# Compression sums of a two-block kernel, moved from one to four 32-column groups of the array, with the hidden layer's gelu read from PSUM

## The chip, the cores and the metric

The kernel runs on one core of a Trainium2 chip. The metric is the device time of one execution in microseconds, as the median of several runs. Five engines work from queues of their own and wait for each other by semaphores: TensorE (PE, matrix products), ScalarE (ACT), VectorE (DVE), GpSimd (POOL) and SyncE (SP), whose queue starts nearly all loads from memory.

## The reference

Two transformer blocks in fp32 over 256 tokens of width 1024. The first has four swiglu layers, a short convolution and a differential attention. The second, in which the change lies, has one projection `w_in` of 5400 columns whose parts feed an HGRN2 mixer and a sparse attention, and then two branches, `w_out` and a feed-forward layer. Of the sparse attention this is the part that matters:

```
def compress(tok, pe, w1, w2):
    blocks = tok[:, blk_idx] + pe[None, None, :, None, :]
    flat = blocks.transpose(0, 1, 3, 2, 4).reshape(bsz, n_cmp, G, CMP_LEN * HD)
    return (jax.nn.gelu(flat @ w1) @ w2).transpose(0, 2, 1, 3)

kc = compress(kc_tok, pe_k, w1_k, w2_k)
vc = compress(vc_tok, pe_v, w1_v, w2_v)
```

With 256 tokens there are 15 blocks of 32 tokens in each of 2 groups, so `flat` has 30 rows of 32 x 64 = 2048 numbers, `w1` is 2048 x 256 and `w2` 256 x 64. The keys `kc` and the values `vc` go through it once each.

## The kernel before

Everything stays on the chip between stages; weights come from memory. Weights pass through four slots: `raw` (as loaded, 8 KB a partition), and for most of them `whi` and `wlo`, a high part that ACT rounds off (L1431) and a low rest that DVE subtracts (L2005). A large product is then three fast ones: high by high, low by high, high by low (L527 to L529). A slot's `raw` may be loaded again when `lo_done` of its entry is counted, which DVE's subtraction does. PE, ACT and DVE each run a list of steps that is written out by hand (`pe_mixers`, `act_mixers`, `dve_mixers`); SP loads the entries of one stream in their order. Nothing is reordered by a planner: an engine that waits holds back all that stands behind in its list.

The change lies in the mixers. There PE alternates between pieces of the `w_in` product (`win(g, part)`, four parts for a group of 512 columns, into the two PSUM banks `GU`) and the attention units 0 to 7. For unit u, `scores(u)` (L1144, L1148) fills two banks of `DD`, DVE takes the maxima (L2529), ACT the exponentials `exps(u)` (L1821), PE turns the result in `probs_t(u, c)` (L564) into bank c of `TB`, ACT copies it out in `probs(u, c)` (L1830), PE multiplies it with the values in `values(u)` (L1166 to L1168), and DVE reads that in `outputs(u)`. The two banks of `TB` serve all transposes in turn: who writes a bank next waits for `t_used` of what stood in it, and the order in each bank is the lists `MIX0` and `MIX1`.

Between units 3 and 5 stand the compression sums, which use weights as loaded, in plain fp32, with no split. `compress(i, half)` (L1178) multiplies the 30 rows of blocks (stationary, from `ff_k` or `ff_v`) with `w1` (moving, 256 columns) over 8 of the 16 slices of 128 inputs, and counts `lo_done` of its slot, so SP may load it again: with `w_in`'s group 9 (slots 2 and 3) and group 10. In the records each fp32 product is two instructions. The 30 x 256 sums lie in partitions 0 to 29 of bank i of `GU`. ACT applies gelu to them (`gelu(i)`, L1836) into `gel`, PE turns that in two pieces of 30 x 128 (`hidden_fill(i)`, L564), ACT copies the keys' turned hidden layer to `g1k` (`hidden_copy`, L1840), DVE the values' to `g1x`, four times beside each other (`hidden_copies`, L2559). Then `keys_of_blocks` (L1191) and `values_of_blocks` (L1200) multiply with `w2`, and ACT spreads the keys in `kc_block_copy` (L1847). The first piece of `win(9)` writes `GU` again and therefore waits for `gelu_ready`.

A pair of products elsewhere in the mixers matters for the prediction. `ho_products` adds, for each of four heads, a 128-column product (L1118) and then products with 64 stationary columns (L1123) to one half of the same bank's partitions: for the first 128 tokens one such product, to partitions 64 to 127, and for the second 128 tokens two, to partitions 0 to 63 and to 64 to 127, with different moving data.

Of the kernel before, what the change touches and what calls it, by code (L numbers as in the profile page):

```python
# [27 lines left out]
P = 128  # L28
# [3 lines left out]
S = TT * P  # L32
# [159 lines left out]
def two_blocks(nc, a, out, stop=None):  # L192
    ctx = ExitStack()
    with ctx:
        def sb(name, shape, dt=F32):
            return ctx.enter_context(nc.sbuf_tensor(name, shape, dt))

        def sem(name):
            return ctx.enter_context(nc.semaphore(name))
# [26 lines left out]
        rs = sb("rs", [P, 40])  # L226
        r8 = sb("r8", [P, TT])
        nhalf = sb("nhalf", [P, 16])
        GU = ctx.enter_context(nc.psum_tensor("GU", [P, 2, 512], F32))
        DD = ctx.enter_context(nc.psum_tensor("DD", [P, 4, 512], F32))  # L230
        TB = ctx.enter_context(nc.psum_tensor("TB", [P, 2, 512], F32))
# [30 lines left out]
        def view(buf, e):  # L262
            return buf[:, 0:e.kt * e.cols].rearrange("p (k n) -> p k n", k=e.kt)
# [28 lines left out]
        def P3(lo, n, base=0, width=N_IN):  # L292

            return proj[:, base:base + TT * width].rearrange("p (t n) -> p t n", t=TT)[:, :, lo:lo + n]
# [112 lines left out]
        pflat = psc[:, :, :].rearrange("p b n -> p (b n)")  # L407
        csc, pc, pcT = pflat[:, 0:240], pflat[:, 240:480], pflat[0:120, 480:736]
        merged = tmp[:, :, :]
        o4, gel = P3(C_V, 256), P3(C_V + 256, S)[0:2 * NCMP, :, :]  # L410
        gate_cols = P3(C_GATE, 24)

        def qT2(j, lo_, n_):
# [11 lines left out]
        def win_at(g):  # L425

            return seg["w_in"] + 2 * g if g < 9 else seg["w_in_end"] + 2 * (g - 9)
# [9 lines left out]
        attn_ready, am_ready, kv_ready, st_ready = (sem(x_) for x_ in ("attn_ready", "am_ready", "kv_ready", "st_ready"))  # L437
        ho_ready, ho_copied, hss_ready, hr_ready, ya_ready = (sem(x_) for x_ in ("ho_ready", "ho_copied", "hss_ready", "hr_ready", "ya_ready"))
        red_ready, trig_ready, rope_ready, ffk_ready = (sem(x_) for x_ in ("red_ready", "trig_ready", "rope_ready", "ffk_ready"))
        gelu_ready, cmp_ready, kcT_ready, vbd_ready = (sem(x_) for x_ in ("gelu_ready", "cmp_ready", "kcT_ready", "vbd_ready"))  # L440
        csc_ready, cmx_ready, cexp_ready, pc_ready = (sem(x_) for x_ in ("csc_ready", "cmx_ready", "cexp_ready", "pc_ready"))
        oc_ready, yb_ready = sem("oc_ready"), sem("yb_ready")
        UNITS = 8
# [77 lines left out]
        def _(pe):  # L521
# [36 lines left out]
            def bank_transposes(bank, blocks, rows=P):  # L558

                if n.t[bank]:  # L560
                    pe.wait_ge(t_used[bank], n.t[bank])
                for c, src in blocks:
                    r, m = src.shape[0], src.free_size()
                    mm = pe.transpose(TB[0:m, bank, c:c + r], src, ident[0:r, 0:r])  # L564
                mm.then_inc(t_ready[bank], 1)
                n.t[bank] += 1
# [479 lines left out]
            def pe_mixers():  # L1046
# [110 lines left out]
                def values(u):  # L1157

                    b, vals = u % 2, unit(u)[4]
                    for c in range(2):  # L1160
                        pe.wait_ge(t_used[c], spot(base, f"T{u}{c}"))
                    pe.wait_ge(t_used[b], n.t[b])
                    for i in range(2):
                        lo_ = 3 * P * i
                        o0, o1 = (slice((2 * i + q) * 64, (2 * i + q) * 64 + 64) for q in range(2))
                        pe.matmul(TB[:, b, o0], at[:, b, lo_:lo_ + P], vals[:, 0, :], start=True, stop=True)  # L1166
                        pe.matmul(TB[:, b, o1], at[:, b, lo_ + P:lo_ + 2 * P], vals[:, 0, :], start=True, stop=False)
                        mm = pe.matmul(TB[:, b, o1], at[:, b, lo_ + 2 * P:lo_ + 3 * P], vals[:, 1, :], start=False, stop=True)  # L1168
                    mm.then_inc(t_ready[b], 1)
                    n.t[b] += 1  # L1170

                def compress(i, half):

                    e, f_ = ent[seg["cmp"] + 2 * i + half], (ff_k, ff_v)[i]
                    pe.wait_ge(loaded[e.slot], 32 * (e.raw_before + 1))
                    pe.wait_ge(ffk_ready, i + 1)
                    for k in range(8 * half, 8 * half + 8):
                        mm = pe.matmul(GU[0:2 * NCMP, i, 0:256], f_[:, k, :, :].rearrange("p g c -> p (g c)"),  # L1178
                                       view(raw[e.slot], e)[:, k % 8, :], start=(k == 0), stop=(k == 15))
                    mm.then_inc(lo_done[e.slot], 1)  # L1180

                def hidden_fill(i):

                    pe.wait_ge(gelu_ready, i + 1)
                    bank_transposes(i, [(32 * hh, gel[:, i, hh * P:(hh + 1) * P]) for hh in range(2)])

                def keys_of_blocks():

# [107 lines left out]
                scores(4)  # L1296
                probs_t(3, 1)
                compress(1, 0)
                hidden_fill(0)
                compress(1, 1)  # L1300
                values(3)
                scores(5)
                pe.wait_ge(gelu_ready, 2)
                win(9, "a0")
                hidden_fill(1)
                scores(6)
                probs_t(4, 0)
                win(9, "a1")
# [112 lines left out]
        def _(act):  # L1421
# [11 lines left out]
            def split_to(i):  # L1433
                while n.next < min(i, len(ent)):
                    split(ent[n.next])
                    n.next += 1
# [295 lines left out]
            def act_mixers():  # L1732
# [96 lines left out]
                    act.wait_ge(t_ready[c], spot(base, f"T{u}{c}"))  # L1829
                    nc.scalar.activation(at[:, u % 2, 3 * P * c:3 * P * (c + 1)], TB[:, c, 0:3 * P], ACT.Copy).then_inc(t_used[c], 1)  # L1830

                def gelu(i):

                    e = ent[seg["cmp"] + 2 * i + 1]
                    act.wait_ge(lo_done[e.slot], e.raw_before + 1)
                    nc.scalar.activation(gel[:, i, :], GU[0:2 * NCMP, i, 0:S], ACT.Gelu_apprx_tanh).then_inc(gelu_ready, 1)  # L1836

                def hidden_copy():
                    act.wait_ge(t_ready[0], spot(base, "gtk"))
                    nc.scalar.activation(g1k, TB[:, 0, 0:64].rearrange("p (h n) -> p h n", h=2)[:, :, 0:30], ACT.Copy)\  # L1840
                        .then_inc(t_used[0], 1)

                def kc_block_copy():
                    act.wait_ge(t_ready[0], spot(base, "W2"))
# [49 lines left out]
                exps(3)  # L1894
                probs(2, 1)
                probs(3, 0)
                gelu(0)
                split_to(win_at(9) + 1)
                probs(3, 1)
                split_to(win_at(9) + 1 + 1)  # L1900
                gelu(1)
                exps(4)
                split_to(win_at(10) + 1)
                hidden_copy()
                split_to(win_at(10) + 1 + 1)
                exps(5)
                probs(4, 0)
                kc_block_copy()
                split_to(seg["branch"] + 0 + 1)
# [81 lines left out]
        def _(dve):  # L1991
# [198 lines left out]
            def dve_setup():  # L2190

                dve.wait_ge(cols_ready, 2)
                nc.vector.tensor_scalar(gsub, col2[:, R_SUB:R_SUB + 1], 1.0 - LAMBDA_INIT, None, ALU.mult).then_inc(gsub_ready, 1)

            def dve_cu(g):

# [178 lines left out]
            def dve_mixers():  # L2375
# [176 lines left out]
                    yv = heads_of(unit(u)[1])  # L2552
                    chain(nc.vector.tensor_tensor(yv, yv, o4[:, b, :].rearrange("p (i t d) -> p i t d", i=2, t=TT), ALU.add))

                def hidden_copies():

                    dve.wait_ge(t_ready[1], spot(base, "gtv"))
                    for hh in range(2):
                        ins = nc.vector.tensor_copy(g1x[:, hh, :, :, :], TB[:, 1, 32 * hh:32 * hh + 30]  # L2559
                                                    .rearrange("p (g c) -> p g c", g=2).unsqueeze(2).broadcast_to([P, 2, 4, 15]))  # L2560
                    ins.then_inc(t_used[1], 1)

                def block_values_diag():

                    dve.wait_ge(t_ready[1], spot(base, "VC"))
# [118 lines left out]
                split_to(win_at(9) + 1 + 1)  # L2684
                maxima(5)
                split_to(win_at(10) + 1)
                hidden_copies()
                split_to(win_at(10) + 1 + 1)
                maxima(6)
                split_to(seg["branch"] + 0 + 1)  # L2690
# [202 lines left out]
```

## Time and profile before

| what | value |
|---|---|
| median of the runs | 1413.6 us (1412.82 to 1416.67, 3 runs) |
| span of the profiled execution | 1415.0 us |
| PE busy | 1381.6 us, 98% of the span |
| DVE busy | 808.2 us, 57% |
| ACT busy | 682.4 us, 48% |
| mean read from memory | 174 GB/s over the span |

The profile is of one execution. Times of the trace count from its first instruction. Busy time of PE includes the tail of each product, which lies beside the next one; how long a group holds PE is therefore read from its start to the start of what follows. PEld are the weight loads, which run beside products. PEclk is the share of the full TensorE clock that was granted: 1.00 is 2.4 GHz, 0.50 is 1.2 GHz.

### The profile page before, as it was taken

The page shows a single profiled execution, that of the slowest core. Times are in us where ns is not written, and L with a number is a line of the kernel's source. Part 1 is how long each engine was busy: PE and PEld are TensorE (multiplying, and loading weights), DVE is VectorE, ACT ScalarE, POOL GpSimd, SP SyncE. Part 2 cuts the span into 40 slices and gives each one's busy share as a digit, 9 for nine tenths or more (in the row PEclk, how much of TensorE's full clock was granted, in tenths as well). Part 3 has the DMA queues.
Part 4 walks back from the last instruction along what each step waited for, and adds up shares of the span by engine and source line. Part 5 has one row for each costly group of instructions (what it writes and reads, how often), then busy time and mean ns, then how long its engine had stood idle before and what let it go on. Part 6 is the DMA issues. An engine that isn't in the chain of part 4 may idle for free.

```text
span 1415.0 us, 17379 instructions
## 1 busy us (share of the span) xinstructions
PE 1381.6 (98%) x6524; PEld 1130.3 (80%) x6524; DVE 808.2 (57%) x886; ACT 682.4 (48%) x873; POOL 36.8 (3%) x100
## 2 busy tenths in 40 slices
PE   6999999999999999999999999999999999999997
PEld 4888888888888888888877788888787678888886
DVE  4444567674455655454568755446676457665543
ACT  5344455454444554433467643445663455553442
POOL 1000000000000000000001100000000000000000
PEclk9999999999999999999999999999999989999999
DMA  7555655546656554565651365555543243565540
GB/s 255 201 184 197 200 190 184 188 144 196 195 179 223 178 185 143 188 197 181 237 184 55 119 199 187 187 199 202 186 177 120 70 171 120 179 222 194 178 163 30
DMA packets 160156, 247.09 MB, mean 175 GB/s; under 512 B 9006, under 2 KB 104424, under 8 KB 160104
## 3 DMA queue, kind: packets, MB, share of 16 engines
q1 hardware_dynamic: 159824, 246.28, 52.3%
q8 instruction: 35, 0.57, 0.2%
q14 instruction: 17, 0.14, 0.0%
q10 hardware_dynamic: 280, 0.10, 0.0%
HBM read 245.30 MB, written 1.05 MB: 174 GB/s over the span
## 4 chain that ended last, share of the span: by engine, by line
PE 95%; ACT 3%; DVE 1%; issue 1%; POOL 0%; DMA 0%; ACTq 0%; POOLq 0%; DVEq 0%
PE GU L527 15%; PE GU L529 15%; PE GU L528 15%; PE DD L527 11%; PE DD L529 11%; PE DD L528 11%; PE GU L592 4%; PE TB L564 3%; PE GU L599 2%; PE TB L720 2%; PE GU L1178 1%; ACT xh L1443 1%; ACT whi L1431 1%; PE DD L1148 0%; DMA sg<-in_hgrn_norm_g 0%
## 5 line engine op out<-in xcount | busy, mean ns | idle before, releaser
L2005 DVE TENSOR_TENSOR wlo<-raw,whi 128x2048 fp32r<-128x2048 f32 (+1 forms) x226 | 513.9, 2282 | 271.3 <-ACT whi L1431 271.2
L1431 ACT ACTIVATE whi<-raw 128x2048 fp32r<-128x2048 f32 (+1 forms) x226 | 429.9, 1909 | 175.8 <-PE DD L529 166.5
L527 PE MATMUL GU<-whi,xh 128*128 128x512 f32 (+1 forms) x944 | 373.0, 395 | 2.9 <-DVE hid L2122 2.9
L529 PE MATMUL GU<-whi,xl 128*128 128x512 f32 (+1 forms) x944 | 367.5, 389 | 0.0
L528 PE MATMUL GU<-wlo,xh 128*128 128x512 f32 (+1 forms) x944 | 366.5, 388 | 0.0
L527 PEld LDWEIGHTS GU<-whi,xh 128*128 128x128 f32 x944 | 177.7, 188 | 39.3 <-issue 4.9
L529 PEld LDWEIGHTS GU<-whi,xl 128*128 128x128 f32 x944 | 177.6, 188 | 37.4
L528 PEld LDWEIGHTS GU<-wlo,xh 128*128 128x128 f32 x944 | 177.8, 188 | 34.6
L527 PE MATMUL DD<-whi,hth 128*128 128x512 f32 x496 | 194.7, 393 | 0.0
L529 PE MATMUL DD<-whi,htl 128*128 128x512 f32 x496 | 193.2, 390 | 0.0
L528 PE MATMUL DD<-wlo,hth 128*128 128x512 f32 x496 | 193.1, 389 | 0.0
L1531 ACT ACTIVATE hth<-TB 128x512 fp32r<-128x512 f32 x54 | 31.5, 598 | 172.2 <-PE TB L720 172.2
L529 PEld LDWEIGHTS DD<-whi,htl 128*128 128x128 f32 x496 | 93.1, 188 | 19.5
L528 PEld LDWEIGHTS DD<-wlo,hth 128*128 128x128 f32 x496 | 93.2, 188 | 18.8
L527 PEld LDWEIGHTS DD<-whi,hth 128*128 128x128 f32 x496 | 93.1, 188 | 18.7
L1542 ACT ACTIVATE sg<-GU,rs 128x256 f32<-128x256 f32 x88 | 41.8, 476 | 113.3 <-PE GU L529 108.7
L2115 DVE TENSOR_TENSOR htl<-TB,hth 128x512 fp32r<-128x512 f32 x54 | 36.7, 690 | 93.8 <-ACT hth L1531 93.8
L527 PE MATMUL DD<-whi,xh 128*128 128x512 f32 x224 | 88.9, 397 | 0.2 <-DVE xl L2310 0.2
L529 PE MATMUL DD<-whi,xl 128*128 128x512 f32 x224 | 87.4, 390 | 0.0
L528 PE MATMUL DD<-wlo,xh 128*128 128x512 f32 x224 | 87.2, 389 | 0.0
L2122 DVE SCALAR_TENSOR_TENSOR hid<-GU,rs,sg 128x256 f32<-128x256 f32 x88 | 42.3, 481 | 45.6 <-ACT sg L1542 45.6
L1443 ACT ACTIVATE xh<-TB,col 128x128 fp32r<-128x128 f32 x144 | 39.5, 381 | 27.8 <-PE TB L564 27.8
(276 smaller groups left out, 1087.4 us busy)
## 6 DMA issues: line engine op xcount, KB each, us to landing
raw<-in_w_ffn_gate SPq DMA_DIRECT2D x88, 512.0 KB, 4.0
raw<-in_w_ffn_up SPq DMA_DIRECT2D x88, 512.0 KB, 4.9
raw<-in_w_ffn_down SPq DMA_DIRECT2D x88, 512.0 KB, 4.3
raw<-in_w_ff SPq DMA_DIRECT2D x64, 512.0 KB, 4.2
raw<-in_w_in SPq DMA_DIRECT2D x40, 512.0 KB, 4.5
raw<-in_w_conv_in SPq DMA_DIRECT2D x24, 512.0 KB, 4.8
raw<-in_w_kv SPq DMA_DIRECT2D x16, 512.0 KB, 4.7
raw<-in_w_conv_out SPq DMA_DIRECT2D x8, 512.0 KB, 4.8
```

The costliest lines, as they stand in the source:

```text
L527: pe.matmul(dst, h, w_h, start=start, stop=False)
L528: pe.matmul(dst, h, w_l, start=False, stop=False)
L529: return pe.matmul(dst, l, w_h, start=False, stop=stop)
L564: mm = pe.transpose(TB[0:m, bank, c:c + r], src, ident[0:r, 0:r])
L592: pe.matmul(dst[:, 0:m], xh[:, 4 * half + k, ts], view(w[e.slot], e)[:, k, :], start=(half == 0 and k == 0 and w is whi), stop=False)
L1431: nc.scalar.activation(whi[s][:, 0:size], raw[s][:, 0:size], ACT.Copy).then_inc(hi_done[s], 1)
L1443: ins = nc.scalar.activation(xh[:, 4 * b + kk, t * P:(t + 1) * P], TB[:, b, kk * P:(kk + 1) * P], ACT.Copy, scale=cols(4 * b + kk))
L1531: nc.scalar.activation(hth[:, 2 * b:2 * b + 2, :].rearrange("p k n -> p (k n)"), TB[:, b, :], ACT.Copy).then_inc(hth_done[b], 1)
L1542: nc.scalar.activation(sg[:, t, 0:FG], GU[:, t, 0:FG], ACT.Silu, scale=rcol(pre, t)).then_inc(sg_done[t], 1)
L2005: nc.vector.tensor_tensor(wlo[s][:, 0:size], raw[s][:, 0:size], whi[s][:, 0:size].bitcast(F32), ALU.subtract).then_inc(lo_done[s], 1)
L2115: nc.vector.tensor_tensor(htl[:, 2 * b:2 * b + 2, :].rearrange("p k n -> p (k n)"), TB[:, b, :], hth[:, 2 * b:2 * b + 2, :].rearrange("p k ...
L2122: nc.vector.scalar_tensor_tensor(out=hid[:, t, 0:FG], in0=GU[:, t, FG:512], scalar=rcol(pre, t), in1=sg[:, t, 0:FG], op0=ALU.mult, op1=ALU ...
```

## The change

The lists of PE, ACT and DVE change only around the compression sums; two new sources stand in for two old ones.

1. Product k of a compression sum writes partitions 32(k mod 4) to 32(k mod 4) + 29 of its bank, so it uses 32 columns of the array beginning there. Each bank then holds four partial bands.
2. ACT copies all 128 partitions of the bank to SBUF (`parts_copy(i)`), with no gelu.
3. `hidden_sums(i)` takes the place of `hidden_fill(i)`: the copied bands are the stationary side (two pieces of 128 columns), a selector `quads` of 128 x 30 the moving one. `quads` has a one where a partition's number modulo 32 is the column's, so the product adds the four bands and turns them at once. DVE makes it once, at the start, from the identity.
4. gelu reads the turned sums from PSUM: `gelu_keys` into `g1k`, `gelu_values` into `g1x`, both on ACT. DVE's `hidden_copies` is gone.
5. On PE, `hidden_fill(0)` stood between compress(1, 0) and compress(1, 1); `hidden_sums(0)` stands behind values(3). `win(9, a0)` waits for the two copies in place of the two gelus.
6. On ACT, the second bank's work moves ahead of the split of `w_in`'s second half, both gelus stand behind exps(4), and the two splits of group 10 stand on either side of exps(5).

```diff
+        quads = sb("quads", [P, 32])
...
-        o4, gel = P3(C_V, 256), P3(C_V + 256, S)[0:2 * NCMP, :, :]
+        o4, parts = P3(C_V, 256), P3(C_V + 256, S)
...
-                        mm = pe.matmul(GU[0:2 * NCMP, i, 0:256], f_[:, k, :, :].rearrange("p g c -> p (g c)"),
-                                       view(raw[e.slot], e)[:, k % 8, :], start=(k == 0), stop=(k == 15))
+                        r0 = 32 * (k % 4)
+                        mm = pe.matmul(GU[r0:r0 + 2 * NCMP, i, 0:256], f_[:, k, :, :].rearrange("p g c -> p (g c)"),
+                                       view(raw[e.slot], e)[:, k % 8, :], start=(k < 4), stop=(k >= 12))
...
-                def hidden_fill(i):
-
-                    pe.wait_ge(gelu_ready, i + 1)
-                    bank_transposes(i, [(32 * hh, gel[:, i, hh * P:(hh + 1) * P]) for hh in range(2)])
+                def hidden_sums(i):
+
+                    pe.wait_ge(parts_ready, i + 1)
+                    pe.wait_ge(t_used[i], n.t[i])
+                    for hh in range(2):
+                        mm = pe.matmul(TB[:, i, 32 * hh:32 * hh + 30], parts[:, i, hh * P:(hh + 1) * P], quads[:, 0:2 * NCMP],
+                                       start=True, stop=True)
+                    mm.then_inc(t_ready[i], 1)
+                    n.t[i] += 1
...
-                    nc.scalar.activation(gel[:, i, :], GU[0:2 * NCMP, i, 0:S], ACT.Gelu_apprx_tanh).then_inc(gelu_ready, 1)
+                    nc.scalar.activation(parts[:, i, :], GU[:, i, 0:S], ACT.Copy).then_inc(parts_ready, 1)
...
-                    nc.scalar.activation(g1k, TB[:, 0, 0:64].rearrange("p (h n) -> p h n", h=2)[:, :, 0:30], ACT.Copy)\
+                    nc.scalar.activation(g1k, TB[:, 0, 0:64].rearrange("p (h n) -> p h n", h=2)[:, :, 0:30], ACT.Gelu_apprx_tanh)\
...
+                def gelu_values():
+                    act.wait_ge(t_ready[1], spot(base, "gtv"))
+                    for hh in range(2):
+                        ins = nc.scalar.activation(g1x[:, hh, :, :, :], TB[:, 1, 32 * hh:32 * hh + 30]
+                                                   .rearrange("p (g c) -> p g c", g=2).unsqueeze(2).broadcast_to([P, 2, 4, 15]),
+                                                   ACT.Gelu_apprx_tanh)
+                    ins.then_inc(t_used[1], 1)
...
+                dve.wait_ge(const_ready, 1)
+                nc.vector.tensor_reduce(quads[:, :], ident[:, :].rearrange("p (q r) -> p r q", q=4), AX.X, ALU.add)
```

PE's list from compress(1, 0) to values(3), before; `GU<-raw,sg` are the compression sums, `TB<-ident,proj` is hidden_fill(0), `TB<-proj,at` the first products of values(3):

```order
L1178 MATMUL GU<-raw,sg 30x256 [waits ffk_ready,loaded0]
L1178 MATMUL GU<-raw,sg 30x256 x7
L564 MATMUL TB<-ident,proj 128x30 [waits t_used0,gelu_ready]
L564 MATMUL TB<-ident,proj 128x30
L1178 MATMUL GU<-raw,sg 30x256 [waits ffk_ready,loaded1]
L1178 MATMUL GU<-raw,sg 30x256 x7
L1166 MATMUL TB<-proj,at 128x64 [waits t_used1,t_used0]
```

The same place after, up to the first product of scores(5); `TB<-quads,proj` is hidden_sums(0):

```order
L1180 MATMUL GU<-raw,sg 30x256 [waits ffk_ready,loaded0]
L1180 MATMUL GU<-raw,sg 30x256 x7
L1180 MATMUL GU<-raw,sg 30x256 [waits ffk_ready,loaded1]
L1180 MATMUL GU<-raw,sg 30x256 x7
L1167 MATMUL TB<-proj,at 128x64 [waits t_used1,t_used0]
L1168 MATMUL TB<-proj,at 128x64
L1169 MATMUL TB<-proj,at 128x64
L1167 MATMUL TB<-proj,at 128x64
L1168 MATMUL TB<-proj,at 128x64
L1169 MATMUL TB<-proj,at 128x64
L1189 MATMUL TB<-quads,proj 128x30 [waits t_used0,parts_ready]
L1189 MATMUL TB<-quads,proj 128x30
```

The two calls of the second sum now stand side by side, and the turned piece of the first comes behind values(3).

ACT's list from the second gelu to probs(4, 0), before; `sm,small<-DD,small` are the four pieces of exps, `whi<-raw` the splits of group 10, `small<-TB` is hidden_copy, `at<-TB` probs(4, 0):

```order
L1836 ACTIVATE proj<-GU 30x256 [waits lo_done1]
L1821 ACT_TABLE_LOAD
L1821 ACTIVATE sm,small<-DD,small 128x128 [waits mx_ready]
L1821 ACTIVATE sm,small<-DD,small 128x256
L1821 ACTIVATE sm,small<-DD,small 128x128
L1821 ACTIVATE sm,small<-DD,small 128x256
L1431 ACTIVATE whi<-raw 128x1120 [waits used0,loaded0]
L1840 ACTIVATE small<-TB 128x60 [waits t_ready0]
L1431 ACTIVATE whi<-raw 128x1120 [waits used1,loaded1]
L1821 ACTIVATE sm,small<-DD,small 128x128 [waits mx_ready]
```

The same place after, from the end of exps(4); L1847 is gelu_keys, L1853 gelu_values, L1837 probs(4, 0):

```order
L1847 ACT_TABLE_LOAD
L1847 ACTIVATE small<-TB 128x60 [waits t_ready0]
L1853 ACTIVATE junk<-TB 128x120 [waits t_ready1]
L1853 ACTIVATE junk<-TB 128x120
L1438 ACTIVATE whi<-raw 128x1120 [waits used0,loaded0]
L1828 ACT_TABLE_LOAD
L1828 ACTIVATE sm,small<-DD,small 128x128 [waits mx_ready]
L1828 ACTIVATE sm,small<-DD,small 128x256
L1828 ACTIVATE sm,small<-DD,small 128x128
L1828 ACTIVATE sm,small<-DD,small 128x256
L1438 ACTIVATE whi<-raw 128x1120 [waits used1,loaded1]
L1837 ACTIVATE at<-TB 128x384 [waits t_ready0]
```

Both table loads and both gelus now stand between exps(4) and exps(5), and gelu_values, which waits for PE, stands ahead of the splits of group 10.

## Rows read from the trace of the kernel before

**Rows 1.** The page: chain of work that ended last, shares by engine.

```profile
PE 95%; ACT 3%; DVE 1%; issue 1%; POOL 0%; DMA 0%; ACTq 0%; POOLq 0%; DVEq 0%
```

**Rows 2.** Timeline of PE: start, us, engine, line, operation, tiles, stationary, moving, count.

```profile
1115.06 3.64 PE L1178 MATMUL GU<-raw,sg 128*30 128x256 f32 x16
1118.63 0.55 PE L564 MATMUL TB<-ident,sm 128*128 128x128 f32 x3
1119.11 3.64 PE L1178 MATMUL GU<-raw,sg 128*30 128x256 f32 x16
...
1125.43 0.55 PE L564 MATMUL TB<-ident,sm 128*128 128x128 f32 x3
...
1133.28 0.43 PE L1166 MATMUL TB<-proj,at 128*128 128x64 f32 x2
...
1136.03 0.50 PE L527 MATMUL GU<-whi,xh 128*128 128x512 f32 x1
...
1138.98 0.31 PE L564 MATMUL TB<-ident,proj 30*128 30x30 f32 x2
1139.22 0.62 PE L1144 MATMUL DD<-hth 128*128 128x384 f32 x2
...
1143.76 0.52 PE L1191 MATMUL TB<-small,junk 128*128 128x30 f32 x4
1144.12 0.53 PE L564 MATMUL TB<-ident,sm 128*128 128x128 f32 x3
```

**Rows 3.** Timeline of PE in ho_products, first and second 128 tokens.

```profile
1085.77 0.43 PE L1123 MATMUL DD<-sm,hid 128*64 128x128 f32 x2
1086.13 0.49 PE L1118 MATMUL DD<-proj,at 128*128 128x128 f32 x2
...
1087.33 0.44 PE L1123 MATMUL DD<-sm,hid 128*64 128x128 f32 x4
1087.70 0.49 PE L1118 MATMUL DD<-proj,at 128*128 128x128 f32 x2
```

**Rows 4.** Timeline of the weight loads (PEld) at the second of these.

```profile
1087.33 0.20 PEld L1123 LDWEIGHTS DD<-sm,hid 128*64 128x64 f32 x4
```

**Rows 5.** Line L1178, its weight loads: count, shortest, median, longest ns, first and last.

```profile
L1178 PEld LDWEIGHTS GU<-raw,sg x64: 104/108/108, 1115.1 to 1132.8; 128*30 128x30 f32 x64
```

**Rows 6.** Timeline of ACT around the compression sums; in brackets idle time and its end.

```profile
1116.94 0.21 ACT L1821 ACTIVATION_READ_ACCUMULATOR sm<-DD,small 128x1 f32 x1
...
1123.79 1.91 ACT L1431 ACTIVATE whi<-raw 128x2048 fp32r<-128x2048 f32 x1 [0.63 <-DMA raw<-in_w_in]
...
1127.82 1.91 ACT L1431 ACTIVATE whi<-raw 128x2048 fp32r<-128x2048 f32 x1 [1.26 <-DMA raw<-in_w_in]
...
1133.78 1.28 ACT L1821 ACT_TABLE_LOAD   x1
1135.07 0.37 ACT L1821 ACTIVATE sm<-DD,small 128x128 f32<-128x128 f32 x1
...
1136.67 1.15 ACT L1431 ACTIVATE whi<-raw 128x1120 fp32r<-128x1120 f32 x1
1137.70 0.23 ACT L1840 ACTIVATE small<-TB 128x60 f32<-128x60 f32 x1
...
1141.27 0.49 ACT L1830 ACTIVATE at<-TB 128x384 f32<-128x384 f32 x1 [0.71 <-PE TB L564]
```

**Rows 7.** Timeline of DVE at the start and around the compression sums.

```profile
12.61 2.29 DVE L2005 TENSOR_TENSOR wlo<-raw,whi 128x2048 fp32r<-128x2048 f32 x1 [1.64 <-ACT whi L1431]
...
1125.62 1.02 DVE L2529 TENSOR_REDUCE small<-DD 128x2 f32<-128x256 f32 x2 [8.09 <-PE DD L1148]
...
1127.31 2.28 DVE L2005 TENSOR_TENSOR wlo<-raw,whi 128x2048 fp32r<-128x2048 f32 x1
```

**Rows 8.** Windows: length, busy PE, PEld, DVE, ACT, POOL, granted clock, DMA share, GB/s.

```profile
1022.00:1024.00 2.00, 0.33 (x4) 0.09 (x3) 2.00 (x2) 2.00 (x3) 0.00 (x0) 1.00 0.00 0
...
1157.00:1160.00 3.00, 2.93 (x15) 2.75 (x15) 2.36 (x8) 0.40 (x1) 0.00 (x0) 0.57 0.00 0
```

More of the change, by code:

```diff
@@ L439, in two_blocks @@
         red_ready, trig_ready, rope_ready, ffk_ready = (sem(x_) for x_ in ("red_ready", "trig_ready", "rope_ready", "ffk_ready"))
-        gelu_ready, cmp_ready, kcT_ready, vbd_ready = (sem(x_) for x_ in ("gelu_ready", "cmp_ready", "kcT_ready", "vbd_ready"))
+        parts_ready, cmp_ready, kcT_ready, vbd_ready = (sem(x_) for x_ in ("parts_ready", "cmp_ready", "kcT_ready", "vbd_ready"))
         csc_ready, cmx_ready, cexp_ready, pc_ready = (sem(x_) for x_ in ("csc_ready", "cmx_ready", "cexp_ready", "pc_ready"))
@@ L1298, in pe_mixers @@
                 compress(1, 0)
-                hidden_fill(0)
                 compress(1, 1)
                 values(3)
+                hidden_sums(0)
                 scores(5)
-                pe.wait_ge(gelu_ready, 2)
+                pe.wait_ge(parts_ready, 2)
                 win(9, "a0")
-                hidden_fill(1)
+                hidden_sums(1)
                 scores(6)
@@ L1830, in probs, with parts_copy, gelu_keys @@
                     nc.scalar.activation(at[:, u % 2, 3 * P * c:3 * P * (c + 1)], TB[:, c, 0:3 * P], ACT.Copy).then_inc(t_used[c], 1)
-                def gelu(i):
+                def parts_copy(i):
                     e = ent[seg["cmp"] + 2 * i + 1]
                     act.wait_ge(lo_done[e.slot], e.raw_before + 1)
-                    nc.scalar.activation(gel[:, i, :], GU[0:2 * NCMP, i, 0:S], ACT.Gelu_apprx_tanh).then_inc(gelu_ready, 1)
-                def hidden_copy():
+                    nc.scalar.activation(parts[:, i, :], GU[:, i, 0:S], ACT.Copy).then_inc(parts_ready, 1)
+                def gelu_keys():
                     act.wait_ge(t_ready[0], spot(base, "gtk"))
-                    nc.scalar.activation(g1k, TB[:, 0, 0:64].rearrange("p (h n) -> p h n", h=2)[:, :, 0:30], ACT.Copy)\
+                    nc.scalar.activation(g1k, TB[:, 0, 0:64].rearrange("p (h n) -> p h n", h=2)[:, :, 0:30], ACT.Gelu_apprx_tanh)\
                         .then_inc(t_used[0], 1)
+                def gelu_values():
[5 more added lines that the diff above has]
+                    ins.then_inc(t_used[1], 1)
                 def kc_block_copy():
@@ L1896, in act_mixers @@
                 probs(3, 0)
-                gelu(0)
+                parts_copy(0)
                 split_to(win_at(9) + 1)
                 probs(3, 1)
+                parts_copy(1)
                 split_to(win_at(9) + 1 + 1)
-                gelu(1)
                 exps(4)
+                gelu_keys()
+                gelu_values()
                 split_to(win_at(10) + 1)
-                hidden_copy()
+                exps(5)
                 split_to(win_at(10) + 1 + 1)
-                exps(5)
                 probs(4, 0)
@@ L2553, in add_outputs @@
                     chain(nc.vector.tensor_tensor(yv, yv, o4[:, b, :].rearrange("p (i t d) -> p i t d", i=2, t=TT), ALU.add))
[L2555 to L2561, printed above, removed]
                 def block_values_diag():
@@ L2686, in dve_mixers @@
                 split_to(win_at(10) + 1)
-                hidden_copies()
                 split_to(win_at(10) + 1 + 1)
```

## The prediction

> **What bounds the kernel now.** I read the chain of the page first: TensorE (PE) is 95% of the work that ended last [rows 1]. So a change is worth what it takes from PE's queue, less the new waits of PE. Next I read PE's timeline around the compression sums [rows 2]. compress(0,0) begins at 1115.06 and the next work at 1118.63, with nothing idle between: a call holds PE for 3.57 us. Its eight products are recorded as sixteen passes of 30 stationary and 256 moving columns, so 0.223 us for each; four calls take 14.3 us. Last I read ScalarE (ACT) and VectorE (DVE) in the same stretch [rows 6, 7]: they wait for PE or for weights, so with PE that much faster they come into question as the next to be late.
>
> **The sums in four column groups.** All 32 products stay. Before, all add into columns 0 to 29 of the array, one behind the other; now product k goes to columns 32(k mod 4), so a call is four chains of two products, or four passes each. Do chains in different columns run side by side? The trace has one such pair. L1123 adds 64-column products to the bank of the HGRN outputs: with one product (two records) L1123 starts at 1085.77 and L1118 follows at 1086.13, 0.36 us later; with two products for the two column halves (four records) it starts at 1087.33 and L1118 at 1087.70, 0.37 us later [rows 3]. The second product costs 0.01 us, though both have moving data of their own and write the same bank. Their four weight loads lie within 0.20 us, beside the first product [rows 4]. Bounds for a call: from below 4 x 0.223 = 0.89 us; from above 3.57 us, all in line. I stand by the L1123 pair, as it is the same kind of product and differs in two halves against four quarters: 0.89 + 3 x 0.01, and 0.05 for a change of array form (0.36 less two passes of half the length, 0.22, leaves at most 0.14, most of which is in the 0.223 already). That is **0.97 us, 2.60 less per call, 10.40 us for four**.
>
> The Trainium skill, "TensorE: Matmul & The Clock Gate", Part 3, gives 2.38 times the speed for three column tiles; 79% of three kept for four would be an estimate of 1.13 us a call and 0.6 us less gain. No run here shows three.
>
> **First wait: probs_t(3,0).** PE is free at 1116.03. The transposes of probs_t(3,0) need exps(3), whose last piece ends at 1116.94 + 0.21 = 1117.15 [rows 6]; before, compress(0,0) covered that. PE starts at about 1117.2: a wait of **1.17 us**. compress(0,1), values(2) and all behind them are queued behind it. PE is then 1.43 us early, after compress(0,1) 4.03, compress(1,0) 6.63, compress(1,1) 9.23.
>
> **The selector products.** hidden_fill took 0.24 us (1138.98 to 1139.22 [rows 2]). hidden_sums is two fp32 products with 128 stationary and 30 moving columns, the form of keys_of_blocks, 1143.76 to 1144.12, 0.36 us [rows 2]. Twice 0.12 more: **0.24 us**, all on PE.
>
> **What is nearly late.** Weights of w_in's group 9: ACT's split waited for them until 1123.79, 5.09 us behind the end of compress(0,0) (1115.06 + 3.64 = 1118.70), which frees their slot [rows 2, 6]. That end is now 1116.1, so the split runs 1121.2 to 1123.1 (1.91 us), and probs(3,1), queued behind it on ACT, is done at 1123.6 (0.49). values(3), which needs it, is reached at 1133.28 - 9.23 - 0.23 (the old fill is no longer ahead of it) = 1123.8. Cover 0.2 us: weights later than that cost PE one for one. The low halves (wlo): scores(4) ends at 1125.43 + 0.07 - 4.03 = 1121.5; from there maxima(4) and outputs(2) took 1125.62 to 1127.31, and the split 2.28 [rows 7], so ready at 1125.6; win(9,a0) is reached at 1136.03 - 9.11 = 1126.9. Cover 1.3 us. The second half's split ran at 1127.82, 5.07 us behind the end of compress(0,1) (1119.11 + 3.64), which is now 1118.7: it moves to 1123.8 at the earliest, in fact behind parts_copy(1) at 1124.4. exps(4) stands behind it on ACT and ends at about 1127.9; scores(6), which needs it, is reached at 1139.22 - 9.0 = 1130.2. parts_copy has 128 rows for 30, a change bounded by copies of 0.49 us and less, beside PE's work. The new sum for quads stands in front of DVE's first split, where DVE idled 1.64 us [rows 7]: nothing.
>
> **Second wait: keys_of_blocks.** It writes the bank that probs(4,0) reads, so it waits for ACT. Before, ACT did gelu(1) ahead of exps(4) and DVE the copies of the values' hidden layer. Now ACT has, in this order: the table load, gelu_keys, gelu_values, a split of 1120, another table load, exps(5), a split, probs(4,0). gelu_values waits for hidden_sums(1), which starts at 1138.98 - 9.11 = 1129.87 and ends 0.52 later (L1191's busy time [rows 2]), 1130.39. By then ACT has its table and gelu_keys behind it (exps(4) ends at 1127.9, the load takes 1.29, gelu_keys 0.23). From 1130.45: two gelus of 128x120, between 0.23 (128x60 copy) and 0.37 (128x128 exponential) each, I take 0.55 in all, to 1131.0; split 1.03 (1136.67 to 1137.70), table 1.29 (1133.78 to 1135.07), exps(5) 1.60 (1135.07 to 1136.67), split 1.03, probs(4,0) 0.49 [rows 6]: 1136.44. PE reaches keys_of_blocks at 1143.76 - 8.99 = 1134.77 and starts at 1136.5: a wait of **1.73 us**. Behind this ACT, DVE and PE are all early by about the same, and the order is as before.
>
> **Sum.** 10.40 - 1.17 - 0.24 - 1.73 = 7.26 us. The profiled span of 1415.0 becomes 1407.7. The median of the runs shown, 1413.6, lies 1.4 below that span; the same 7.3 us from it gives **1406.3 us**.
>
> **Rivals.**
> Two at a time. The densest stream that rows show is two fp32 products at once; four would read twice as much moving data in a time. If only two go, a call is 8 x 0.223 + 0.08 = 1.86 us: 4 x 1.71 = 6.84 gained, first wait 0.28, the others as above: 4.6 us, 1409.0 us. For it: no row has four. Against: the pair cost 0.01 us, no sign of a limit near.
>
> The clock falls. At 1157 to 1160 the granted clock is 0.57, on its way from 2.4 to 1.2 GHz, after 30-column products and waits; but at 1022 to 1024 PE was busy 0.33 of 2 us and the clock stayed at 1.00 [rows 8]. Around the second wait PE has 1.73 us idle and two short groups. If the clock falls there, the 24 products of win(9,b0) and win(9,b1), by the 12 of win(9,a0) (1136.03 to 1138.98 [rows 2]) 5.9 us, take twice as long: 1.4 us are left, 1412.2 us.
>
> Weight loads in line. Rows show loads beside a running product of another column half [rows 3, 4] and of the same columns (loads of 0.108 us in a rhythm of 0.223 us [rows 2, 5]). If across four groups each of the 16 loads stood on its own, a call is 0.97 + 1.73 = 2.70 us: 3.48 gained, no first wait, 1.97 lost: 1412.1 us. The Trainium skill, same page and part, has this as a rule, that a weight load overlaps a running product only when its row group differs. By it the time is this rival's, since all groups share the rows; the trace disagrees, as L1123's loads of 128 rows lie beside L1123's product.
>
> No gain and slower. If chains don't overlap at all, a call stays at 3.57, and 0.24 + 1.73 = 1.97 us are lost: 1415.6. If each change of column group also drains the array, at the 0.14 us above, seven more changes in each of four calls add 3.9: 1419.5 us, **slower**. The change loses from 3.57 - 1.97/4 = 3.08 us a call on. Against both stands the L1123 pair.
>
> **How the numbers follow.** Forecast 0.66, two at a time 0.14, clock 0.08, no overlap 0.05, loads 0.04, drains 0.03. About 0.3%, or 4.2 us, is what a measurement of this kernel can tell from no change: faster is below 1409.4. The forecast's own bounds: a call of 0.89 to 1.13, gelus of 0.46 to 0.74, weights up to 1 us later, and where in the later stretch at 1.2 GHz the clock changes (some 2 us): 1403.5 to 1409. To hold eight in ten with the two-at-a-time case and part of the clock's, the range is 1403.5 to 1411.0. Faster: 0.66 x 0.95 + half of two at a time + a little of the clock = 0.73; same: 0.24; slower: 0.03, the drains.
>
> **What would show it.** In the changed trace each compress call holds PE for 0.95 to 1.1 us, matmuls of four groups start some 10 ns apart; PE idles 1.2 us before probs_t(3,0) for exps L1828, and 1.5 to 2 us before keys_of_blocks for probs L1837; the granted clock stays at 1.00 until the old fall. It is wrong if a call takes 1.8 us or more, if values(3) waits for ACT behind the weights, or if ACT's gelus with their two table loads hold up more than keys_of_blocks.

## The result, and the profile after

The changed kernel takes 1410.1 us (median of 18 runs, 1408.7 to 1414.2), and the kernel before, run beside it, 1415.4 us (18 runs, 1412.8 to 1420.1): a ratio of 0.9969 (95% interval 0.9960 to 0.9979). By the ratio that is 4.4 us less (the medians lie 5.3 us apart), at the edge of what can be told from no change, where 7.3 us were forecast. The time lies in the forecast range (1403.5 to 1411.0), near its upper end. The profiled execution spans 1407.0 us against 1415.0.

The page's chain of work that ended last, answering to [rows 1], hardly moves:

```profile
PE 94%; ACT 3%; DVE 1%; issue 1%; DMA 0%; POOL 0%; ACTq 0%; POOLq 0%; DVEq 0%
```

The timeline of PE around the compression sums, answering to [rows 2] (start, us, engine, line, operation, tiles, stationary, moving, count, and in brackets idle time and its end):

```profile
1115.20 1.07 PE L1180 MATMUL GU<-raw,sg 128*30 128x256 f32 x16
1117.35 0.55 PE L565 MATMUL TB<-ident,sm 128*128 128x128 f32 x3 [1.08 <-ACT sm L1828]
1117.82 1.07 PE L1180 MATMUL GU<-raw,sg 128*30 128x256 f32 x16
1118.82 0.43 PE L1167 MATMUL TB<-proj,at 128*128 128x64 f32 x2
...
1122.05 1.93 PE L1180 MATMUL GU<-raw,sg 128*30 128x256 f32 x32
1123.91 0.43 PE L1167 MATMUL TB<-proj,at 128*128 128x64 f32 x2
...
1125.30 0.58 PE L1189 MATMUL TB<-quads,proj 128*128 128x30 f32 x4
1125.72 0.60 PE L1145 MATMUL DD<-hth 128*128 128x384 f32 x2
...
1129.98 0.52 PE L1189 MATMUL TB<-quads,proj 128*128 128x30 f32 x4
1130.34 0.60 PE L1145 MATMUL DD<-hth 128*128 128x384 f32 x2
...
1134.63 0.39 PE L530 MATMUL GU<-whi,xl 128*128 128x512 f32 x1
1136.58 0.60 PE L1198 MATMUL TB<-small,junk 128*128 128x30 f32 x4 [1.56 <-ACT at L1837]
...
1138.36 0.63 PE L528 MATMUL GU<-whi,xh 128*128 128x512 f32 x1
1138.78 0.63 PE L529 MATMUL GU<-wlo,xh 128*128 128x512 f32 x1
...
1141.26 0.39 PE L529 MATMUL GU<-wlo,xh 128*128 128x512 f32 x1
1141.49 0.39 PE L530 MATMUL GU<-whi,xl 128*128 128x512 f32 x1
```

A compress call holds PE for 1.00 us (1117.82 to 1118.82), two side by side for 1.86. The first wait is 1.08 us, the second 1.56 by the bracket, or 1.72 from 1134.86, where another product could have followed the last one at 1134.63. All this is as forecast. The last four rows are not: behind the second wait, products of `win(9, b0)` start 0.42 us apart and later 0.23.

The weight loads (PEld) of the first call, to be set beside [rows 5]: sixteen loads within 0.59 us, beside the products.

```profile
1115.19 0.59 PEld L1180 LDWEIGHTS GU<-raw,sg 128*30 128x30 f32 x16 [0.17 <-issue]
```

The timeline of ACT, answering to [rows 6]:

```profile
1121.30 1.91 ACT L1438 ACTIVATE whi<-raw 128x2048 fp32r<-128x2048 f32 x1 [1.95 <-DMA raw<-in_w_in]
1123.11 0.47 ACT L1837 ACTIVATE at<-TB 128x384 f32<-128x384 f32 x1
...
1125.10 1.91 ACT L1438 ACTIVATE whi<-raw 128x2048 fp32r<-128x2048 f32 x1 [0.67 <-DMA raw<-in_w_in]
...
1130.54 0.43 ACT L1853 ACTIVATE junk<-TB 128x120 f32<-128x120 f32 x2 [0.39 <-PE TB L1189]
...
1135.93 0.50 ACT L1837 ACTIVATE at<-TB 128x384 f32<-128x384 f32 x1
```

The split of group 9 runs from 1121.3 (forecast 1121.2), probs(3,1) ends at 1123.6 (1123.6), probs(4,0) at 1136.4 (1136.44). So these times are as the sum said, to a tenth of a microsecond. One step between them is not: the split of the second half starts at 1125.1 for a forecast 1124.4, as its weights came later, and exps(4) ends at 1128.6 for 1127.9; PE does not feel it. What differs is the clock. Windows of the changed kernel, answering to [rows 8] (length, busy PE, PEld, DVE, ACT, POOL, granted clock, DMA share, GB/s):

```profile
1137.00:1138.00 1.00, 1.00 (x8) 0.86 (x8) 1.00 (x3) 0.75 (x3) 0.00 (x0) 0.86 0.82 301
1138.00:1141.00 3.00, 3.00 (x9) 2.35 (x8) 1.76 (x2) 2.03 (x2) 0.00 (x0) 0.50 0.87 298
1141.00:1154.00 13.00, 11.65 (x85) 10.01 (x83) 7.08 (x17) 6.43 (x23) 0.00 (x0) 0.99 0.30 101
1154.00:1155.00 1.00, 0.43 (x2) 0.20 (x2) 0.90 (x5) 0.37 (x2) 0.00 (x0) 0.89 0.00 0
1155.00:1158.00 3.00, 2.91 (x4) 1.36 (x5) 0.75 (x2) 0.04 (x1) 0.00 (x0) 0.50 0.00 0
1158.00:1168.00 10.00, 10.00 (x81) 9.60 (x80) 6.34 (x16) 4.64 (x8) 0.00 (x0) 0.99 0.01 2
```

TensorE is at 1.2 GHz from 1137.7 to 1141.1, which the kernel before was not, and again from 1154.8 to 1158.2. The profile of before has one fall in the mixers, and not at the same place in the list. It begins earlier there, in values(5), where the changed kernel's begins only behind block_probs_t, and it is longer:

```profile
1156.00:1157.00 1.00, 0.29 (x3) 0.05 (x1) 0.90 (x4) 0.93 (x4) 0.00 (x0) 1.00 0.00 0
1157.00:1158.00 1.00, 0.93 (x6) 0.96 (x7) 0.53 (x2) 0.40 (x1) 0.00 (x0) 0.71 0.00 0
1158.00:1167.00 9.00, 7.80 (x24) 4.84 (x24) 4.07 (x12) 1.30 (x4) 0.00 (x0) 0.50 0.00 0
1167.00:1168.00 1.00, 1.00 (x9) 1.00 (x8) 0.48 (x3) 1.00 (x2) 0.00 (x0) 0.67 0.00 0
```

Executions of the same kernel differ in these stretches, and their times go with the mean granted clock: the kernel before takes about 1413 us at 0.998 and 1416.7 at 0.993; the changed kernel 1408.7 to 1409.3 at 0.995 and 1412.6 to 1414.2 at 0.991. The experiments therefore had two questions: does the sum of the steps hold at a full clock, and where does the clock go?

### The profile page after: what moved, and what is told of

Same layout as the page of the kernel before. It is cut to its first block, busy times and chain, and to the rows that moved or that the text cites. A ratio compares the mean times of both kernels' runs of the same rounds, so it can differ in the third digit from the quotient of the medians.

```text
span 1407.0 us, 17388 instructions
## 1 busy us (share of the span) xinstructions
PE 1371.0 (97%) x6528; PEld 1125.3 (80%) x6528; DVE 808.0 (57%) x885; ACT 682.8 (49%) x875; POOL 36.8 (3%) x100
## 4 chain that ended last, share of the span: by engine, by line
PE 94%; ACT 3%; DVE 1%; issue 1%; DMA 0%; POOL 0%; ACTq 0%; POOLq 0%; DVEq 0%
PE GU L528 15%; PE GU L530 15%; PE GU L529 15%; PE DD L528 11%; PE DD L530 11%; PE DD L529 11%; PE GU L593 4%; PE TB L565 2%; PE GU L600 2%; PE TB L721 2%; ACT xh L1450 1%; ACT whi L1438 1%; PE DD L1149 0%; DMA sg<-in_hgrn_norm_g 0%; PE GU L1229 0%
```

## Experiments

The same measure serves for all traces: **the stretch**, from the start of compress(0,0) to the start of `fill(ya, 1)` inside win(10), two marks which every kernel here has. Before, it is 1173.15 - 1115.06 = 58.09 us, after 1165.02 - 1115.20 = 49.82. All waits and falls in question lie in it; one more fall of 3.4 us, near 33 us, which the profiles of both kernels have and those of e6, e7, e8 and e10 have not, lies far ahead of it.

**e1, the changed kernel once more**, in twelve executions.

> The changed kernel once more, on the chip of the next three. Theory A (clock): the four-group sums give the 7.3 us of the sum up to the end of the wait at keys_of_blocks, and a fall of the granted clock to 1.2 GHz behind that wait, in the products of win(9,b0), takes 1.6 us or more of it back; executions differ by how long the clock lies low, so those with a mean granted clock of 0.995 end near 1409 us and those with 0.991 near 1413.5, median 1410. Theory B (no clock effect): the executions differ without regard to the granted clock. Both: a call of compress holds PE for 1.0 us, waits of 1.1 us before probs_t(3,0) and 1.7 us before keys_of_blocks.

1411.2 us (12 runs) against 1413.1, ratio 0.9973 (0.9961 to 0.9986). Mean clocks range from 0.991 to 0.997, six of twelve at 0.992, and the times go with them as theory A says: 1408.2 and 1408.8 us at 0.995, 1412.8 at 0.991. Its profile has the same two falls, 3.4 us each, and a stretch of 49.73 us. So the gain is small and real.

**e2, one column group again**, with all the rest of the change. Each sum leaves one band; the other rows that are copied hold old numbers.

```diff
-                        r0 = 32 * (k % 4)
+                        r0 = 0
-                                       ... start=(k < 4), stop=(k >= 12))
+                                       ... start=(k == 0), stop=(k == 15))
```

> All products of a sum add into columns 0 to 29 as before, everything else as changed; the selector then adds three bands of old numbers, so the sums are not the reference's. If column groups are the whole gain: a call holds PE for 3.57 us, no wait before probs_t(3,0), and against the kernel before it loses the two selector products (0.24 us), a wait of 1.5 to 1.7 us before keys_of_blocks, and under theory A about 1.6 us or more by the clock behind that wait: 2 to 4 us slower than before. If the copies, the gelus from PSUM or the moved steps carry a part of the gain, it is level with before or faster.

1419.3 us, ratio 1.0031 (1.0018 to 1.0043): slower than before. A call takes 3.57 us again, the first wait is gone, the second stays:

```profile
1115.11 3.64 PE L1180 MATMUL GU<-raw,sg 128*30 128x256 f32 x16
...
1145.63 0.60 PE L1198 MATMUL TB<-small,junk 128*128 128x30 f32 x4 [1.56 <-ACT at L1837]
```

The column groups are the whole gain, and the rest of the change only costs. How much was missed: the loss is 4.4 us by the ratio, for 2 to 4 expected, and the fall that theory A put behind the second wait is not in this profile, whose one fall of 6.8 us comes later. At the same mean clock of 0.995 the two kernels lie 2.2 us apart (medians of three and five executions, 1417.5 and 1415.3 us), close to the 0.24 + 1.73 of the steps. But ten of the twelve executions are at 0.995 or below, against 12 of 28 of the kernel before.

**e8, two column groups** (one execution; here two of the four bands hold old numbers).

```diff
-                        r0 = 32 * (k % 4)
+                        r0 = 64 * (k % 2)
-                                       ... start=(k < 4), stop=(k >= 12))
+                                       ... start=(k < 2), stop=(k >= 14))
```

> The changed kernel with the products of a sum in two column groups, at partitions 0 and 64 (the selector then adds two bands of old numbers, so the sums are not the reference's). If chains in different columns run fully beside each other: a call holds PE for 8 x 0.216 + 0.12 = 1.85 us, against 1.0 us with four groups. If two groups already are the limit of the moving data: 1.0 us would have been impossible, so a call is nearer to 1.0 or to 3.6 by another rule.

```profile
1115.87 1.92 PE L1180 MATMUL GU<-raw,sg 128*30 128x256 f32 x16
1117.72 0.43 PE L1167 MATMUL TB<-proj,at 128*128 128x64 f32 x2
...
1120.95 3.65 PE L1180 MATMUL GU<-raw,sg 128*30 128x256 f32 x32
1124.53 0.43 PE L1167 MATMUL TB<-proj,at 128*128 128x64 f32 x2
```

A call is 1.85 us, or 1.79 with two side by side: eight passes of 0.223. Four groups take half of that again, so nothing limits the chains at two. (1409.1 us; this execution has a fall of 6.8 us, from 1153.3 on, and none behind the second wait.)

**e3, no second wait.** ACT does probs(4, 0) ahead of exps(5).

```diff
+                probs(4, 0)
                 exps(5)
...
-                probs(4, 0)
```

> The changed kernel, with ACT's probs(4,0) moved ahead of exps(5) and of the second split of group 10, so that the bank is free when PE reaches keys_of_blocks. Both theories: the wait of 1.7 us before keys_of_blocks goes. Theory A: with PE busy there the clock stays at 1.00 behind it, so 1.6 us or more come on top: 3.3 to 5 us below the changed kernel, about 1406. Theory B: 1.7 us below the changed kernel, about 1408.4.

1408.0 us (6 runs, 1405.2 to 1408.3), ratio 0.9945 (0.9927 to 0.9964). That is 3.2 us below e1, between theory B (1.7) and theory A (3.3 to 5), and it decides for neither. keys_of_blocks starts at 1134.91 with no wait, and no fall stands behind it; the later fall is 10.2 us long in this profile, and four of six executions are at a clock of 0.993.

**e4, the second wait filled.** Seven products of 512 columns that nobody reads stand on PE ahead of keys_of_blocks.

```diff
                 win(9, "a1")
...
+                for _ in range(7):
+                    pe.matmul(TB[:, 1, :], xh[:, 0, 0:P], view(whi[eb.slot], eb)[:, 0, :], start=True, stop=True)
```

> The changed kernel, with seven idle products of 512 columns (1.6 us, into the other transpose bank, read by nobody) ahead of the wait at keys_of_blocks. The wait for ACT is as long as before, but PE works through it. Theory A: the clock stays at 1.00 behind it, 1 to 2.5 us below the changed kernel. Theory B: no change, or up to 0.3 us slower.

1405.9 us (11 runs, 1404.9 to 1412.6), ratio 0.9954 (0.9936 to 0.9971): 5.3 us below e1, where theory B had no change and theory A 1 to 2.5. keys_of_blocks starts at 1136.27, as late as with the wait, but no fall follows there; one of 6.8 us comes later in this profile, whose execution is at 0.995. Six of the eleven executions are at 0.998 (1404.9 to 1405.9) and four at 0.991 or 0.992 (1411.7 to 1412.6). So, to judge by the clocks, the same work meets more of a later fall in one execution than in another.

**e5 and e6, both kernels with the later waits filled.** Further down PE waits three times in both kernels: ahead of values(5), block_probs_t and block_values. Idle products of 280 columns go there, and they fit into the waits: from values(5) to block_values it is 3.51 us in e6 (1149.37 to 1152.88) as in the profile after; e5 is the kernel before, e6 the changed one with e4's products too.

```diff
+                idle(7)
                 values(5)
                 probs_t(7, 0)
+                idle(7)
                 block_probs_t()
+                idle(5)
```

> The kernel before, with idle fast products (7, 7 and 5 of 280 columns, read by nobody) on PE in the three waits around values(5), block_probs_t and block_values, where its clock falls. If the spread of the kernel before is that fall alone, the clock stays at 1.00 here, its executions agree within 1 us and lie at 1410 to 1411.5, where the runs of before with the highest clock (0.999) lie. If the spread comes from elsewhere, it stays as wide.

> The changed kernel with idle products in the wait at keys_of_blocks and in the same three later waits, so that neither place lets the clock fall. Theory A (the sum of 7.3 us holds, the rest of the difference is the clock): 7.0 to 7.8 us below the kernel before with idle products, about 1403.5, executions within 1 us. Theory B (the change gives less than its sum, whatever the clock): 4 to 5 us below it, about 1406.5.

e5 takes 1412.27 us (12 runs, 1410.7 to 1412.9; the kernel before beside it 1415.8, ratio 0.9978, 0.9969 to 0.9988). e6 takes 1405.14 us (6 runs, 1404.7 to 1405.5; ratio 0.9928, 0.9913 to 0.9944). Both lie above what was expected (1410 to 1411.5 and 1403.5). Neither profile has a fall in the mixers; windows of e5, at the place of the fall of before:

```profile
1156.00:1158.00 2.00, 2.00 (x19) 1.94 (x17) 1.43 (x5) 1.45 (x5) 0.00 (x0) 1.00 0.00 0
1158.00:1166.00 8.00, 8.00 (x59) 6.87 (x59) 5.59 (x18) 3.16 (x4) 0.00 (x0) 1.00 0.01 2
```

Their difference is **7.13 us**, and that of their stretches 53.87 - 46.69 = 7.18: at a full clock on both sides the change brings what the sum said.

**e9 to e11, which fall costs what.** e9 fills only the later waits, e10 does so with e3's order on ACT, e11 is e6's kernel again beside them.

> The changed kernel with idle products (280 columns, nobody reads them) in the three later waits of PE in the mixers, as in e6, but none in the wait ahead of keys_of_blocks. Theory (behind that wait the granted clock falls for some 3.4 us and the twelve products of win(9,b0) stand at double length): 1.65 us above e6's kernel beside it, 1406.8 us by e6's 1405.1, with windows of granted clock 0.5 near 1137.7 to 1141.1 and none later in the mixers. Rival (the fall at the second wait costs nothing that is not made up later, only the later one costs): level with e6's kernel within 0.4 us.

> The changed kernel with ACT's probs(4,0) moved ahead of exps(5), so that keys_of_blocks does not wait, and the late idle products of e6. Theory (the second wait costs its 1.73 us, and the first stays): 1.7 us below e6's kernel beside it, 1403.4 us, no fall of the clock in the mixers. Rival (PE, early by another 1.7 us, is held by the next late thing, weights or scores): level with e6's kernel within 0.4 us.

> e6's kernel again, as the base of e9 and e10 on their chip. 1405.1 us, all executions within 1 us of each other, no fall of the clock in the mixers.

e11: 1405.44 us (6 runs). e10: 1403.66 us, 1.78 less, with a stretch shorter by 46.71 - 44.90 = 1.81: that is the second wait by itself. (Some products of e10's first call are missing in its trace; its start, 1113.57, is that of their weight loads.) e9: 1405.47 us, level with e11, so the rival holds for the median and the theory misses. Its profile does have the fall behind the second wait, and that execution is one of two at 0.996 (1406.6 and 1407.5); the other four, at 0.997 to 0.999, take 1404.8 to 1405.5 as e11's do. Where the fall occurs, the stretch is 48.25 against 46.71: it costs **1.54 us**, but by their clocks and times the other four do not have it. Windows of e9, with the fall:

```profile
1138.00:1139.00 1.00, 1.00 (x4) 0.81 (x3) 0.00 (x0) 1.00 (x1) 0.00 (x0) 0.50 0.81 252
1139.00:1140.00 1.00, 1.00 (x3) 0.76 (x3) 0.86 (x1) 0.60 (x2) 0.00 (x0) 0.50 1.04 367
```

and of e11, without:

```profile
1138.00:1139.00 1.00, 1.00 (x6) 0.83 (x5) 0.02 (x1) 1.00 (x1) 0.00 (x0) 1.00 0.78 248
1139.00:1140.00 1.00, 1.00 (x6) 0.83 (x5) 0.74 (x1) 0.72 (x2) 0.00 (x0) 1.00 1.00 367
```

The filled later waits alone thus brought the changed kernel from 1411.2 (e1) to 1405.5 us (on another chip; the kernel before took 1413.1 and 1413.5 us beside them). Most of what is missing must lie there.

**e12, the profile of an execution at the low mean clock.**

> The changed kernel once more, to read where an execution at its usual mean clock (0.992, 1411 to 1412 us) loses its time. Theory, since idle products in the three later waits alone brought the median down by 5.7 us: beside the 3.4 us behind keys_of_blocks there is one long stretch of granted clock 0.5 in the mixers, some 10 us between 1148 and 1168, which costs 5 us. Rival: the long stretch lies elsewhere in the kernel, outside the mixers, and the mixers show 3.4 and 3.4 us as in the two profiles so far. An execution at 0.995 (1408 us) would tell neither.

1412.98 us at 0.991, beside 1413.0 for the kernel before at 0.998: in this pair nothing of the gain is left. Windows:

```profile
1137.00:1138.00 1.00, 1.00 (x6) 0.81 (x4) 1.00 (x3) 0.96 (x3) 0.00 (x0) 0.57 0.47 180
1138.00:1141.00 3.00, 3.00 (x10) 2.33 (x9) 1.77 (x2) 1.73 (x2) 0.00 (x0) 0.57 0.91 318
1141.00:1154.00 13.00, 11.47 (x85) 9.90 (x84) 7.11 (x18) 6.46 (x23) 0.00 (x0) 1.00 0.26 90
1154.00:1155.00 1.00, 0.53 (x3) 0.29 (x3) 0.89 (x4) 0.38 (x1) 0.00 (x0) 0.61 0.00 0
1155.00:1167.00 12.00, 12.00 (x44) 9.82 (x45) 5.11 (x13) 2.29 (x2) 0.00 (x0) 0.50 0.01 2
1167.00:1168.00 1.00, 1.00 (x7) 1.00 (x6) 0.00 (x0) 0.00 (x0) 0.00 (x0) 0.57 0.00 0
```

The missing time is here: 3.4 us at 1.2 GHz behind the second wait and 13.6 us from 1154.2 to 1167.9. The fall begins in the waits around block_probs_t, and values(6), values(7) and the first half of win(10), which follow without a pause, stand in it at 1.2 GHz. The theory holds, with 13.6 us for its "some 10" and 6.3 us of time (7.80 - 1.54, from the table below) for its 5.

**e7, the fastest version.** e10's kernel with compress(0, 1) moved ahead of probs_t(3, 0), to put work into the first wait.

```diff
-                probs_t(3, 0)
                 compress(0, 1)
+                probs_t(3, 0)
```

> The changed kernel with probs(4,0) ahead of exps(5) on ACT, with compress(0,1) ahead of probs_t(3,0) on PE, and with the idle products in the three later waits. Both waits go: 1.7 us for the second, 1.0 of 1.1 us for the first (exps(3) ends at 1117.3, PE is there at 1117.2). Theory A: 2.7 us below the changed kernel with idle products, about 1401, the fastest so far. Theory B: the second wait only moves to the exponentials further on (exps(5) is 0.5 us later), 1 us below.

1402.7 us (6 runs, 1402.3 to 1407.9), ratio 0.9921 (0.9902 to 0.9939), and the fastest of all. But the first wait isn't saved, only moved: probs_t(3, 0) still waits 0.22 us, and then values(2) waits 0.73 for ACT's next copy. The stretch is 44.66, 0.24 below e10's and 2.03 below e6's, where theory A had 2.7.

The traces on which the argument rests, in one table; lengths at 1.2 GHz are added up from windows of 1 us as 2 x (1 - granted clock), and the cost is the stretch less that of the same work without a fall (53.87 for the kernel before, 46.71 for the changed one, 44.90 with e3's order):

| kernel | stretch, us | at 1.2 GHz behind the second wait | at 1.2 GHz later | cost, us |
|---|---|---|---|---|
| before | 58.09 | 0 | 10.2 | 4.22 |
| e5, before, later waits filled | 53.87 | 0 | 0 | |
| after | 49.82 | 3.4 | 3.4 | 3.11 |
| e1, after again | 49.73 | 3.4 | 3.4 | 3.02 |
| e12, after again | 54.51 | 3.4 | 13.6 | 7.80 |
| e9, after, later waits filled | 48.25 | 3.4 | 0 | 1.54 |
| e4, after, second wait filled | 49.20 | 0 | 6.8 | 2.49 |
| e11, after, all filled | 46.71 | 0 | 0 | |
| e3, after, no second wait | 49.09 | 0 | 10.2 | 4.19 |
| e10, e3 with later waits filled | 44.90 | 0 | 0 | |

e6 and e7 have no fall; e2 and e8 have none behind the second wait and one of 6.8 us later. Each microsecond at 1.2 GHz costs 0.37 to 0.46 us: products of 512 columns start 0.43 us apart there for 0.23, so at most 0.47 of each is lost, and less where PE waits. With the cost taken so, the profile's gain of 58.09 - 49.82 = 8.27 us is 7.16 (53.87 - 46.71) by the steps, plus 4.22 for the long fall that the profile of before had, less 3.11.

## Why the sum held and the time did not

**The sums in four groups: right.** 0.93 to 1.00 us a call for a forecast 0.97, read from the L1123 pair. Two at a time is refuted by e8 (1.85 against 1.00 us), no overlap and drains by the 1.00 us itself against 3.57 in e2.

**Weight loads in line: this rival is out.** The sixteen loads of a call over four column groups lie within 0.59 us, and a call has no 1.7 us to spare for them. By the Trainium skill, "TensorE: Matmul & The Clock Gate", Part 3, a load should overlap a running product only when its row group differs; the loads here share all row groups, and the trace disagrees: 16 passes in 1.00 us leave no room for 16 loads of 0.108.

**First wait: right.** 1.08 us idle for 1.17. e7 shows that work put there meets ACT again, 0.95 us of waits instead of 1.08.

**Selector products: nearly.** hidden_sums holds PE for 0.42 us (1125.30 to 1125.72) and 0.36 (1129.98 to 1130.34), for 0.36 twice.

**What was nearly late: right.** The first split and probs(3, 1) came within 0.1 us of the forecast times, values(3) did not wait, and the second half's split, 0.7 us later than forecast, delayed nothing: gelu_values, which followed, still waited 0.39 us for PE.

**Second wait: right in size, the second decimal by luck.** 1.56 to 1.72 us for 1.73, and e10 measures 1.78 to 1.81 for the whole of it. The steps on ACT missed in both directions: they began 0.09 us late, the two gelus took 0.32 us for 0.55, and the split behind them 1.15 for 1.03.

**The sum: right at a full clock.** 7.26 us forecast, 7.13 us between e5 and e6.

**The clock: the step that failed.** The prediction left the clock as in the profile of before ("the granted clock stays at 1.00 until the old fall") and gave 0.08 to a fall behind the second wait, on the row where PE idled and the clock stayed [rows 8]; for the place where the later fall ends or begins its bounds allowed some 2 us. Two things came instead. First, the fall behind the second wait occurs in all four profiles of the changed kernel with that wait open (after, e1, e12, e9), though not in e2 and e8. The mechanism was the rival's, its price was not: 3.4 us at 1.2 GHz and 1.54 us of time, for 24 products and 5.9 us. Second, the old fall was not a constant. In the changed kernel it is 3.4 us long in one execution, 13.6 in another, and worth up to 6.3 us. Beside e1, 16 of 28 executions of the kernel before were at a mean clock of 0.997 or more and one of 12 of the changed kernel; over all executions with a clock on record it is 30 of 57 against one of 31. The counts are the same at 0.996 or more, the clock of e9's execution that had the new fall alone, so the new fall by itself does not make them. So the change not only met a new fall, it lost the old one's good cases, and that took back what the sum could not see.

**The base: part of the same step.** The profiled execution of before lay at 0.993 and held a 10.2 us fall of 4.22 us; two of the three runs shown (the median among them) lay 3 to 4 us lower. Taking the sum from that span and from the median alike assumed that the fall would stay as it was.

**What stays open** is how the second wait acts on the later fall. Filling that wait alone (e4) gave six of eleven executions at 0.998, as before the change; filling the later waits alone (e9) brought all six to 0.996 or more. In e3, with no second wait at all, four of six were at 0.993. Two more things stand in the traces that no run was made for. With the second wait open the later fall begins around block_probs_t (after, e1, e2, e8, e12), without it in values(5) (before, e3, e4). And the fall behind the second wait came only where PE had also waited 1.08 us ahead of probs_t(3,0); in e2 there is no such first wait, in e8 one of 0.23 us. Whether the first wait has a part in it is not shown, as the sums differ there too. The counts are small, and what decides in a single execution whether the clock falls in the same waits wasn't found.

## What to carry to other kernels

Products with few stationary columns run side by side in column groups, here 3.6 to 3.8 times as dense, and the working of a hand-made list (lead of one engine, time of the next) forecast its waits to about a tenth of a microsecond, though single steps missed by up to 0.7. But time gained by making TensorE early turns into waits, and behind such waits the clock fell here and slowed the dense work: for each new or moved wait, look at what stands behind it and price that at half the clock, too. Compare kernels at the same mean granted clock to see what the steps bring, count how many executions reach it to see what the clock takes, and profile more than one execution before a fall is taken as part of the base.

## What the runs showed of the hardware that was not expected

Products that nobody reads made both kernels faster: 0.22% for the kernel before (1415.8 to 1412.3 us), and 1411.2 to 1405.1 us for the changed one (e1, e6; each with its own runs of before beside it), with a range of 0.8 us in place of 7. The same wait does not always bring a fall: in e2 and e8 keys_of_blocks waits 1.56 us too, and no fall stands behind it there. And fp32 chains in four column groups, each with its own moving data, took 1.00 us for sixteen passes where one group takes 3.57, with no sign of a limit on the moving side.
